# Where the stationary tiles of a split-fp32 decoder layer lie in SBUF: channel tiles 1056 bytes apart instead of 1024

## The chip, the cores and the metric

The kernel runs on the 8 cores of one Trainium2 chip. The time is device microseconds of the slowest core for one execution. The profiled execution was recorded on all eight cores; unless said otherwise a row is of core 0, the slowest.

## What is computed

One layer of a decoder over 1024 tokens of 1024 channels: a half-step SwiGLU, a combined input projection with sliding-window attention and a gated short convolution, cross attention into 256 memory tokens, a second half-step SwiGLU, and a final norm.

```python
for l in range(DEPTH):
    x = x + 0.5 * swiglu_ffn(rms_norm(x, ffn1_norm[l]), ffn1_w_gu[l], ffn1_w_down[l])
    h = rms_norm(x, mix_norm[l])
    q, k, v, c_pre, b_post, u, g_attn, g_conv = split_cols(h @ w_in[l], IN_WIDTHS)
    attn = sliding_window_gqa(q, k, v, positions, rel_bias, sinks[l])
    conv = b_post * short_conv(c_pre * u, conv_w[l])
    merged = jax.nn.sigmoid(g_attn) * attn + jax.nn.sigmoid(g_conv) * conv
    x = x + merged @ w_out[l]
    x = x + memory_cross_attention(rms_norm(x, xattn_norm[l]), rms_norm(mem, mem_norm[l]),
                                   xattn_wq[l], xattn_wkv[l], xattn_wo[l])
    x = x + 0.5 * swiglu_ffn(rms_norm(x, ffn2_norm[l]), ffn2_w_gu[l], ffn2_w_down[l])
return rms_norm(x, final_norm)
```

## The kernel before

Each core computes 128 tokens and, for the window, also the 128 before them in the first SwiGLU and in k and v. All weights are streamed from HBM as blocks of 128 partitions by 1024 values (512 KB) into the ring `raw` of eight slots. ScalarE rounds a block to fp32r (L868), VectorE makes the remainder (L1144), and both stand as a high and a low half in the ring `wsp` of six slots. Activations are split in the same way. One product is then three fp32r matmuls in `three` (L481 to L483): high by high, high by low, low by high. The activation part is the stationary operand, 128 by 128, and the weights stream as 512 columns.

The stationary operands are `hT` (the normed activations, transposed: two halves, eight channel tiles kt of 256 tokens; used by gate and up, k and v, q, gates, and the query and output projections of the cross attention), `actT` (the transposed SwiGLU product, used by `down`), `qT` (same place as `actT`, used by w_out) and `memhT`. In the keys of the memory (`mk`) the roles are exchanged: `wsp` is stationary and `memhT` streams 256 columns.

Each engine runs its own instruction list in the order in which the code is written, with semaphores between them; nothing is reordered by a scheduler. The stages in order are the first SwiGLU (`f` = 0, two token tiles, 11 chunks; a chunk is four gate-and-up blocks and two down blocks), k, v and q, the convolution inputs with attention between them, the gates, w_out, cross attention, and the second SwiGLU (`f` = 1, one token tile, 11 chunks).

The change is about addresses. SBUF tensors are laid one after another in each partition: `raw` 32 KB, `wsp` 48 KB, `xs` 8 KB, `hT` 16 KB, `memhT` 16 KB, a group of 15,520 bytes that holds `kmT`, `bias` of 16,448 bytes, the unused `gap`, and then an overlay that begins with `sil` and `act` (4 KB each) and `actT` (8 KB).

```python
GAP = 72
hT = sb("hT", [P, 2, DT, 2 * P], F32R)
sb("gap", [P, GAP])
```

So `hT` begins 57,344 bytes (56 times 1024) after `wsp`, and its channel tiles are 1024 bytes apart, its halves 8192. The overlay begins with the residue 512 modulo 1024 counted from `wsp`: the pieces between sum to 16,384 + 15,520 + 16,448 + 288 = 48,640 bytes = 47.5 times 1024. What a matmul streams from `wsp` always starts at a multiple of 2048 bytes of that ring.

Of the kernel before, what the change touches and what calls it, by code (L numbers as in the profile page):

```python
# [7 lines left out]
F32, F32R, BF16, I32 = mybir.dt.float32, mybir.dt.float32r, mybir.dt.bfloat16, mybir.dt.int32  # L8
ALU, ACT, AX = mybir.AluOpType, mybir.ActivationFunctionType, mybir.AxisListType
# [5 lines left out]
P = 128  # L15
D, S, F, M = 1024, 1024, 2816, 256
HALF = 512
DT, MT = D // P, M // P
# [9 lines left out]
CONV_TOK = P + TAPS - 1  # L28
# [80 lines left out]
GATE_BANK = {name: 4 + n % 3 for n, name in enumerate(GATES)}  # L109
MK_BANK = (6, 7, 6, 7, 6, 7, 6, 7)  # L110
GAIN_MEM = 4
GAP = 72

# [22 lines left out]
def hs(h):  # L138
    return slice(h * HALF, (h + 1) * HALF)
# [6 lines left out]
def build(nc, x, mem, memT, weights, consts, places, final_gain, out):  # L146
    with ExitStack() as ctx:
        def sb(name, shape, dt=F32):
            return ctx.enter_context(nc.sbuf_tensor(name, shape, dt))

        def sem(name):
            return ctx.enter_context(nc.semaphore(name))

        def overlay(*groups):

            size = lambda g: sum(int(np.prod(s[1:])) * (2 if d == BF16 else 4) for _, s, d in g)
            found, biggest = [], max(groups, key=size)
            for g in groups:
                if g is not biggest:
                    with ExitStack() as inner:  # L160
                        found += [inner.enter_context(nc.sbuf_tensor(*t)) for t in g]
            found += [ctx.enter_context(nc.sbuf_tensor(*t)) for t in biggest]
            byname = {t.name: t for t in found}
            return [byname[n] for g in groups for n, _, _ in g]
# [2 lines left out]
        raw = sb("raw", [P, RAW, BLOCK])  # L167
        wsp = sb("wsp", [P, SPLIT, 2, BLOCK], F32R)
        xs = sb("xs", [P, 2, D])
        hT = sb("hT", [P, 2, DT, 2 * P], F32R)  # L170
        memhT, gfin, result, ahead_memory = overlay([("memhT", [P, 2, DT, M], F32R)],
                                                    [("gfin", [P, D], F32), ("result", [P, D], F32),
                                                     ("ahead_memory", [P, 2, BLOCK], F32)])
# [8 lines left out]
            [("ahead_values", [P, 2, BLOCK], F32)])  # L182
        sb("gap", [P, GAP])
        (sil, act, actT, begin, hot, inrange, rep,
# [71 lines left out]
        hF_made, cu_made, tap0, tap1, conv_made, conv_turned = (  # L256
            sem(n) for n in ("hF_made", "cu_made", "tap0", "tap1", "conv_made", "conv_turned"))
# [40 lines left out]
        def laid(n, count):  # L298

            at = DT * P * SLICE + (n - HALVED) * P * BLOCK  # L300
            return weights[at:at + count * P * BLOCK].rearrange("(a p n) -> p a n", a=count, p=P)
# [43 lines left out]
        def channel(norm, kt):  # L345
            return DT * norm + kt + 1
# [19 lines left out]
        @block.sync  # L366
        def _(sp):
            def fetch(k):

                if k >= RAW:  # L370
                    n = RING[k - RAW]
                    if n in WHOLE:
                        sp.wait_ge(block_done, n + 1)
                    else:
                        sp.wait_ge(*lows(n))
                sp.dma_start(raw[:, k % RAW:k % RAW + 1, :], laid(RING[k], 1)).then_inc(raw_in[k % RAW], 16)

            def fetch_ahead(k):
                sp.wait_ge(block_done, END[("mk", 5)])
                n = 2 * AHEAD_PAIRS[k]  # L380
                sp.dma_start(ahead[:, 2 * k:2 * k + 2, :], laid(n, 2)
                             ).then_inc(ahead_in[k], 16)

            for kt in range(DT):
                sp.dma_start(first[:, kt, :], weights[kt * P * SLICE:(kt + 1) * P * SLICE].rearrange("(p n) -> p n", p=P)  # L385
                             ).then_inc(first_in[kt], 16)
            for k, n in enumerate(RING):
                fetch(k)
                if n == RAW - 1:
                    sp.dma_start(xs[:, :, :], x).then_inc(x_in, 16)  # L390
                if n in AHEAD_AT:
                    fetch_ahead(AHEAD_AT.index(n))
            sp.wait_ge(scaled_out[0], 1)
            sp.dma_start(out[:, hs(0)], result[:, hs(0)]).then_inc(out_done, 16)
            sp.wait_ge(out_done, 32)

        @block.gpsimd
        def _(pool):
            def distances(r):

                for g in range(4):
                    pool.dma_start(rep[32 * g:32 * g + 32, r % 2, :],  # L402
                                   bass.AP(rel_dram, (g * KEYS // 4 + r * KPR) * P, [[0, 32], [1, KPR * P]])
                                   ).then_inc(rep_in[r % 2], 16)

            pool.memset(ident[:, :], 0.0).then_inc(made_consts, 1)
            pool.memset(ones[:, :], 1.0).then_inc(made_consts, 1)
            pool.wait_ge(made_consts, 2)
            pool.affine_select(out=ident[:, :], in_=ident[:, :], compare_op=ALU.not_equal, fill=1.0,
                               base=0, pattern=[[-1, P]], channel_multiplier=1).then_inc(made_consts, 1)  # L410

            pool.wait_ge(high_made, 2)
            pool.dma_start(ipos[:, :], places).then_inc(pos_in, 16)
            pool.wait_ge(const_in, 16)
            pool.tensor_scalar(tabs[:, 0, :], tab, 1.0, 0.0, ALU.mult, ALU.add).then_inc(tab_high, 1)
            pool.wait_ge(tab_high, 1)
            pool.tensor_tensor(tabs[:, 1, :], tab, tabs[:, 0, :].bitcast(F32), ALU.subtract
                               ).then_inc(tab_ready, 1)

            pool.wait_ge(rel_made, 1)  # L420
            pool.dma_start(bass.AP(rel_dram, 0, [[P, P], [P * P, 2], [1, P]]),
                           near[:, :].rearrange("p (a q) -> p a q", a=2)).then_inc(rel_out, 16)
            pool.wait_ge(rel_out, 16)
            for r in range(2):
                distances(r)
            pool.wait_ge(high_made, MEM_AFTER)
            pool.dma_start(memtok[:, :, :], mem).then_inc(mem_in, 16)
            pool.dma_start(memx[:, :, :], memT).then_inc(mem_in, 16)

            for r in range(2, BIAS_ROUNDS):  # L430
                pool.wait_ge(hot_made, r - 1)
                distances(r)

            pool.wait_ge(h_low, channel(1, DT - 1))
            pool.tensor_tensor(hF[:, :, :], hT[:, 0, :, 2 * P - CONV_TOK:].bitcast(F32),
                               hT[:, 1, :, 2 * P - CONV_TOK:].bitcast(F32), ALU.add).then_inc(hF_made, 1)

            for i in range(DT):
                if i == 0:
                    pool.wait_ge(rbc_made, 2)  # L440
                    pool.tensor_tensor(rbc[:, :], rbc[:, :], rbc[:, :], ALU.mult).then_inc(rbc_squared, 1)
                    pool.wait_ge(rbc_squared, 1)
                pool.wait_ge(cu_copied, 2 * i + 2)
                if i >= 2:
                    pool.wait_ge(conv_made, i - 1)
                pool.tensor_tensor(cuv[:, i % 2, :], cuw[:, i % 2, 0, :], cuw[:, i % 2, 1, :], ALU.mult
                                   ).then_inc(cu_multiplied, 1)
                pool.wait_ge(cu_multiplied, i + 1)
                pool.tensor_tensor(cuv[:, i % 2, :], cuv[:, i % 2, :], rbc[:, 2 * P - CONV_TOK:], ALU.mult
                                   ).then_inc(cu_made, 1)  # L450
            for e in range(2):
                pool.wait_ge(gate_made[f"ga{e}"], 1)
                pool.wait_ge(att_scaled, e + 1)
                pool.tensor_tensor(att[:, e, :], att[:, e, :], ga, ALU.mult).then_inc(att_gated, 1)

            def fetch_home(name):
                k = 3 + HOMES.index(name)
                n = 2 * AHEAD_PAIRS[k]
                pool.dma_start(home[name][:, :, :], laid(n, 2)
                               ).then_inc(ahead_in[k], 16)  # L460

            pool.wait_ge(p_turned, PAIRS)
            fetch_home("bias")
            pool.wait_ge(xqk_done, 2)
            fetch_home("keys")
            pool.wait_ge(block_done, END[("mv", 1)])
            pool.dma_start(gfin[:, :], final_gain).then_inc(gfin_in, 16)
            fetch_home("memory")
            pool.wait_ge(xpv_done, 2)
            fetch_home("values")  # L470
            fetch_home("weights")

            pool.wait_ge(gfin_in, 16)
            pool.wait_ge(x_added, ADDED[3] + 1)
            pool.tensor_tensor(result[:, hs(0)], xs[:, 1, hs(0)], gfin[:, hs(0)], ALU.mult).then_inc(gained[0], 1)
# [1136 lines left out]
```

## Time and profile before

| | us |
|---|---|
| median of three runs (499.73, 500.46, 544.3) | 500.46 |
| profiled execution | 498.88 |
| its span on core 0 (other cores 495.6 to 496.8) | 497.1 |
| outside the span | 1.8 |
| TensorE matmuls busy | 484.9 |
| VectorE busy | 362.0 |
| ScalarE busy | 315.0 |
| mean granted TensorE clock, cores 0 to 7 | 0.995 to 0.999 |

A matmul's record overlaps with the next one's, since they are pipelined: what a matmul costs in a stream is the distance between two starts (called the pitch here), not the length of its record. "Idle before" in a group of instructions is the time in which the engine stood still just before them. The high run of 544.3 us is a disturbed one and is not compared with.

### The profile page before, as it was taken

To read this page: it belongs to the slowest core of one execution; us is meant where nothing else is said; L and a number is where in the kernel's file an instruction comes from. 1 tells how busy PE (TensorE), PEld (TensorE's weight loads), DVE (VectorE), ACT (ScalarE), POOL (GpSimd) and SP (SyncE) were. 2 spreads that over 40 slices of the span, in tenths; PEclk is the share of its full clock that TensorE was granted. 3 is DMA by queue.
4 is the path that set the end of the run, shared out by engine and by line. 5 is a ranking of instruction groups with operands and counts; after the bars stand their busy time and mean duration, and the time that the engine had idled before them with its cause. 6 is when DMAs were issued, how large, how long until landed. Compare 5 with 4: busy or idle time off the path is not lost.

```text
span 497.1 us, 8256 instructions; the slowest of 8 cores (495.6 to 497.1 us)
## 1 busy us (share of the span) xinstructions
PE 484.9 (98%) x2552; PEld 411.4 (83%) x2552; DVE 362.0 (73%) x463; ACT 315.0 (63%) x452; POOL 40.0 (8%) x72
## 2 busy tenths in 40 slices
PE   7899999999999999999999999999999999999994
PEld 6688888888888888988999888988888878888883
DVE  4679575876978677664335978985843979998983
ACT  5585444437535444574348898768764799888873
POOL 1003210111010000011121001200001000000001
PEclk9999999999999999999999999999999999999998
DMA  7997997745855767549587998999999999998951
GB/s 229 331 336 229 285 316 249 239 125 192 225 161 197 219 184 212 157 133 285 171 255 213 308 330 289 275 341 319 278 326 343 333 318 328 282 277 265 328 186 43
DMA packets 34874, 125.66 MB, mean 253 GB/s; under 512 B 4176, under 2 KB 4304, under 8 KB 34448
## 3 DMA queue, kind: packets, MB, share of 16 engines
q1 hardware_dynamic: 31632, 114.57, 72.5%
q0 software_dynamic: 2912, 10.23, 7.9%
q8 instruction: 22, 0.36, 0.3%
q10 hardware_dynamic: 288, 0.34, 0.2%
q14 instruction: 20, 0.16, 0.1%
HBM read 124.53 MB, written 0.59 MB: 252 GB/s over the span
## 4 chain that ended last, share of the span: by engine, by line
PE 92%; DMA 3%; ACT 2%; DVE 1%; SPq 1%; issue 1%; ACTq 0%; DVEq 0%
PE bank L481 26%; PE bank L483 26%; PE bank L482 26%; PE bank L522 6%; DMA raw<-in_weights 3%; PE bank L550 2%; PE bank L711 1%; PE bank L587 1%; ACT wsp L868 1%; PE bank L697 1%; SPq L385 1%; PE bank L605 1%; PE bank L686 1%; PE bank L816 1%; PE bank L797 1%
## 5 line engine op out<-in xcount | busy, mean ns | idle before, releaser
L868 ACT ACTIVATE wsp<-raw 128x1024 fp32r<-128x1024 f32 x188 | 196.1, 1059 | 94.1 <-PE bank L483 78.1
L1144 DVE TENSOR_TENSOR wsp<-raw,wsp 128x1024 fp32r<-128x1024 f32 x188 | 221.9, 1225 | 14.4 <-ACT wsp L868 13.2
L481 PE MATMUL bank<-wsp,hT 128*128 128x512 f32 x376 | 148.9, 396 | 3.9 <-DVE wsp L1144 2.3
L483 PE MATMUL bank<-wsp,hT 128*128 128x512 f32 x376 | 146.8, 390 | 0.0
L482 PE MATMUL bank<-wsp,hT 128*128 128x512 f32 x376 | 146.4, 389 | 0.0
L481 PEld LDWEIGHTS bank<-wsp,hT 128*128 128x128 f32 x376 | 70.6, 188 | 20.2 <-issue 6.5
L483 PEld LDWEIGHTS bank<-wsp,hT 128*128 128x128 f32 x376 | 70.6, 188 | 15.1
L482 PEld LDWEIGHTS bank<-wsp,hT 128*128 128x128 f32 x376 | 70.7, 188 | 13.8
L481 PE MATMUL bank<-wsp,actT 128*128 128x512 f32 x132 | 53.2, 403 | 0.0
L483 PE MATMUL bank<-wsp,actT 128*128 128x512 f32 x132 | 51.6, 391 | 0.0
L482 PE MATMUL bank<-wsp,actT 128*128 128x512 f32 x132 | 51.5, 390 | 0.0
L522 PE MATMUL bank<-hF,raw 128*128 128x130 f32 x256 | 30.0, 275 | 0.0
L483 PEld LDWEIGHTS bank<-wsp,actT 128*128 128x128 f32 x132 | 24.8, 188 | 5.5
L522 PEld LDWEIGHTS bank<-hF,raw 128*128 128x128 f32 x256 | 29.2, 190 | 0.1
L1305 DVE SCALAR_TENSOR_TENSOR act<-bank,rstd,sil 128x256 f32<-128x256 f32 x33 | 15.0, 481 | 19.1 <-ACT sil L932 18.7
L482 PEld LDWEIGHTS bank<-wsp,actT 128*128 128x128 f32 x132 | 24.9, 188 | 4.7
L481 PEld LDWEIGHTS bank<-wsp,actT 128*128 128x128 f32 x132 | 24.8, 188 | 4.6
L932 ACT ACTIVATE sil<-bank,rstd 128x256 f32<-128x256 f32 x33 | 14.4, 471 | 15.6 <-PE bank L483 15.6
L402 POOL DMA_DIRECT2D rep<-rel_dram x32 | 15.8, 501 | 83.1 <-DVE hot L1257 78.1
L1257 DVE SCALAR_TENSOR_TENSOR hot<-rep,held,inrange 128x1024 fp32r<-128x1024 bf16 x8 | 10.3, 1284 | 13.8 <-PE bank L587 13.7
L481 PE MATMUL bank<-memhT,wsp 128*128 128x256 f32 x64 | 18.5, 289 | 0.0
L483 PE MATMUL bank<-memhT,wsp 128*128 128x256 f32 x64 | 18.1, 283 | 0.0
(186 smaller groups left out, 529.3 us busy)
## 6 DMA issues: line engine op xcount, KB each, us to landing
raw<-in_weights SPq DMA_DIRECT2D x204, 512.0 KB, 7.5
begin<-in_weights SPq DMA_DIRECT2D x8, 384.0 KB, 7.7
ahead<-in_weights SPq DMA_DIRECT2D x3, 1024.0 KB, 12.1
rep<-rel_dram POOLq DMA_DIRECT2D x32, 64.0 KB, 6.0
xs<-in_x SPq DMA_DIRECT2D x1, 1024.0 KB, 18.3
begin<-in_mem POOLq DMA_DIRECT2D x1, 1024.0 KB, 11.7
begin<-in_memT POOLq DMA_DIRECT2D x1, 1024.0 KB, 16.7
ahead_bias<-in_weights POOLq DMA_DIRECT2D x1, 1024.0 KB, 12.4
```

Of the source, the lines that this page charges most:

```text
L385: sp.dma_start(first[:, kt, :], weights[kt * P * SLICE:(kt + 1) * P * SLICE].rearrange("(p n) -> p n", p=P)).then_inc(first_in[kt], 16)
L402: pool.dma_start(rep[32 * g:32 * g + 32, r % 2, :], bass.AP(rel_dram, (g * KEYS // 4 + r * KPR) * P, [[0, 32], [1, KPR * P]])).then_inc(re ...
L481: pe.matmul(o, lhs[0], rhs[0], start=start, stop=False)
L482: pe.matmul(o, lhs[0], rhs[1], start=False, stop=False)
L483: return pe.matmul(o, lhs[1], rhs[0], start=False, stop=stop)
L522: ins = pe.matmul(o[:, 0:CONV_TOK], come(block)[:, kt * P:(kt + 1) * P], hF[:, kt, :], start=kt == 0, stop=kt == DT - 1)
L550: ins = pe.transpose(turn_bank(f)[:, k * W + i * P:k * W + (i + 1) * P], act[:, c % 2, i, k * P:(k + 1) * P], ident[:, :])
L868: e.activation(wsp[:, slot(n), 0, :], come(n), ACT.Copy).then_inc(high_made, 1)
L932: e.activation(sil[:, c % 2, i, :], gu_bank(f, c, i)[:, 0:FC], ACT.Silu, scale=rstd[:, 3 if f else 0, t:t + 1]).then_inc(silu_done, 1)
L1144: e.tensor_tensor(wsp[:, slot(n), 1, :], come(n), wsp[:, slot(n), 0, :].bitcast(F32), ALU.subtract).then_inc(low_made, 1)
L1257: e.scalar_tensor_tensor(out=hot[:, :, :].rearrange("p k q -> p (k q)"), in0=rep[:, r % 2, :], scalar=lim[:, 1:2], in1=inrange[:, :], op0= ...
L1305: e.scalar_tensor_tensor(out=act[:, c % 2, i, :], in0=gu_bank(f, c, i)[:, FC:], scalar=rstd[:, 3 if f else 0, t:t + 1], in1=sil[:, c % 2, ...
```

## The change

The channel tiles of `hT` get a step of 264 values (1056 bytes) in place of 256 (1024 bytes), and the low half begins 8704 bytes after the high half (8 times 1056, and 256 more) in place of 8192. The tensor grows by 1024 bytes, so all that lies behind it moves by 1024; `gap` shrinks by 256 bytes, so the overlay with `actT` and `qT` moves by 768. Because rows of `hT` now have room behind them, the two operands of `hF` get their end written out. Instructions, their order, their shapes and their waits are the same on every engine.

```diff
-GAP = 72
+GAP = 8
+H_STEP, H_PART = 2 * P + 8, 64
...
-        hT = sb("hT", [P, 2, DT, 2 * P], F32R)
+        hT_room = sb("hT_room", [P, 2, DT * H_STEP + H_PART], F32R)
+        hT = hT_room[:, :, 0:DT * H_STEP].rearrange("p a (k q) -> p a k q", k=DT)
...
-            pool.tensor_tensor(hF[:, :, :], hT[:, 0, :, 2 * P - CONV_TOK:].bitcast(F32),
-                               hT[:, 1, :, 2 * P - CONV_TOK:].bitcast(F32), ALU.add).then_inc(hF_made, 1)
+            pool.tensor_tensor(hF[:, :, :], hT[:, 0, :, 2 * P - CONV_TOK:2 * P].bitcast(F32),
+                               hT[:, 1, :, 2 * P - CONV_TOK:2 * P].bitcast(F32), ALU.add).then_inc(hF_made, 1)
```

## Rows read from the trace of the kernel before

**Rows 1.** The page: span, busy time and share of each engine.

```profile
span 497.1 us, 8256 instructions; the slowest of 8 cores (495.6 to 497.1 us)
PE 484.9 (98%) x2552; PEld 411.4 (83%) x2552; DVE 362.0 (73%) x463; ACT 315.0 (63%) x452; POOL 40.0 (8%) x72
```

**Rows 2.** Busy time by stretch: length, five engines, clock, DMA share, GB/s.

```profile
0.00:34.00 34.00, 29.81 (x136) 23.94 (x136) 20.31 (x35) 21.00 (x32) 2.50 (x10) 1.00 0.92 296
34.00:192.00 158.00, 158.00 (x751) 132.02 (x750) 120.77 (x156) 77.15 (x94) 17.68 (x35) 1.00 0.73 220
192.00:300.00 108.00, 108.00 (x736) 97.21 (x735) 64.69 (x91) 69.35 (x132) 12.04 (x19) 1.00 0.76 232
300.00:325.00 25.00, 25.00 (x155) 22.46 (x155) 23.87 (x25) 18.41 (x24) 3.09 (x2) 1.00 0.94 282
325.00:404.00 79.00, 77.70 (x396) 65.37 (x394) 53.03 (x72) 56.88 (x85) 3.42 (x5) 1.00 0.98 323
404.00:491.00 87.00, 86.39 (x388) 70.36 (x388) 77.58 (x84) 70.45 (x86) 0.82 (x1) 1.00 0.83 260
```

**Rows 3.** Groups of instructions by form: busy us, mean ns, idle before.

```profile
L481 PE MATMUL bank<-wsp,hT 128*128 128x512 f32 x376 | 148.9, 396 | 3.9 <-DVE wsp L1144 2.3 <-DVE wsp L1195 1.6
L483 PE MATMUL bank<-wsp,hT 128*128 128x512 f32 x376 | 146.8, 390 | 0.0
...
L481 PE MATMUL bank<-wsp,actT 128*128 128x512 f32 x132 | 53.2, 403 | 0.0
...
L481 PE MATMUL bank<-wsp,qT 128*128 128x512 f32 x16 | 6.2, 390 | 0.0
```

**Rows 4.** Timeline of TensorE, second SwiGLU, settled stream on `hT`.

```profile
404.24 0.39 PE L482 MATMUL bank<-wsp,hT 128*128 128x512 f32 x1
404.47 0.39 PE L483 MATMUL bank<-wsp,hT 128*128 128x512 f32 x1
404.69 0.39 PE L481 MATMUL bank<-wsp,hT 128*128 128x512 f32 x1
...
406.96 0.39 PE L482 MATMUL bank<-wsp,hT 128*128 128x512 f32 x1
```

**Rows 5.** Timeline of TensorE, keys of the memory: 256 columns streamed.

```profile
203.46 0.28 PE L481 MATMUL bank<-memhT,wsp 128*128 128x256 f32 x1
...
204.30 0.28 PE L482 MATMUL bank<-memhT,wsp 128*128 128x256 f32 x1
```

**Rows 6.** Timeline: fp32 (not fp32r) matmuls of 256 columns in the cross scores.

```profile
365.07 1.89 PE L797 MATMUL bank<-kmT,xqT 128*128 128x256 f32 x8
```

**Rows 7.** Timeline of TensorE after four transposes: the stream before it settles.

```profile
448.11 0.48 PE L481 MATMUL bank<-wsp,actT 128*128 128x512 f32 x1
448.43 0.40 PE L482 MATMUL bank<-wsp,actT 128*128 128x512 f32 x1
448.66 0.40 PE L483 MATMUL bank<-wsp,actT 128*128 128x512 f32 x1
448.90 0.40 PE L481 MATMUL bank<-wsp,actT 128*128 128x512 f32 x1
...
450.51 0.39 PE L482 MATMUL bank<-wsp,actT 128*128 128x512 f32 x1
```

**Rows 8.** Timeline of the weight loads: start and length, the same stretch.

```profile
448.90 0.19 PEld L482 LDWEIGHTS bank<-wsp,actT 128*128 128x128 f32 x1
449.13 0.19 PEld L483 LDWEIGHTS bank<-wsp,actT 128*128 128x128 f32 x1
```

**Rows 9.** Busy time by stretch of the instructions that touch `hT` alone.

```profile
34.00:192.00 158.00, 98.81 (x428) 79.47 (x426) 0.00 (x0) 0.00 (x0) 0.00 (x0) 1.00 0.73 220
192.00:300.00 108.00, 43.67 (x180) 33.07 (x180) 3.32 (x8) 3.14 (x8) 2.44 (x1) 1.00 0.76 232
404.00:491.00 87.00, 54.83 (x234) 43.67 (x234) 0.00 (x0) 0.00 (x0) 0.00 (x0) 1.00 0.83 260
```

**Rows 10.** Waits: engine and line, releaser, us in total, times, longest.

```profile
ACT wsp L868 <- PE bank L483: 79.7, 83, 3.0
ACT wsp L868 <- DMA raw<-in_weights: 14.5, 16, 3.9
DVE wsp L1144 <- ACT wsp L868: 13.2, 12, 3.2
```

**Rows 11.** The chain that ended last: one stretch of the convolution inputs.

```profile
236.85 3.58 PE bank L522 x32
```

## The prediction

> **What bounds the kernel now.** I read the page's busy times first: TensorE's matmuls cover 484.9 of 497.1 us, VectorE 362.0, ScalarE 315.0 [rows 1]. The stretches say the same of each stage: from 34 to 300 us TensorE has no pause at all, and in the second SwiGLU it is busy for 86.4 of 87 us while VectorE works 77.6 [rows 2]. The other engines wait for it and not it for them: ScalarE stood still for 79.7 us until a matmul had released a slot of `wsp`, but for 14.5 us until a weight block had landed [rows 10]. Before `hT` matmuls TensorE was idle for 3.9 us in all [rows 3]. So the time is the number of matmuls times their pitch. Only two stretches have something else close behind: the first 34 us (DMA share 0.92, TensorE idle for 4 us) and 300 to 404 us (0.94 and 0.98) [rows 2].
>
> The pitch is what this change can reach, so I took it from the timeline. In a settled stream on `hT` there are 12 pitches from 404.24 to 406.96 us, 2.72 us, so 226.7 ns each [rows 4]. With 256 columns it is 7 pitches from 203.46 to 204.30, 0.84 us, 120 ns [rows 5]. The 256 columns between the two cost 106.7 ns, so 512 columns cost 213.3 ns (2.4 GHz, granted clock 1.00 in rows 2), and **13.3 ns of each fp32r matmul are not columns**. In the fp32 matmuls of the cross scores this rest is smaller: 8 matmuls in 1.89 us with a record of 0.38 at the end leave 7 pitches of 215.7 ns; a column takes twice as long there, so 256 columns are the same 213.3 ns and the rest is 2.4 ns [rows 6]. It looks as if in fp32r the full-rate stream is held up by something that also goes on. What goes on is the load of the next weights: it starts with the matmul and lasts 0.19 us of its 0.23 [rows 7, 8]. Both read SBUF, and the change moves one of the two against the other.
>
> There is a second sign. After other work the pitch is not 226.7 at once: from 448.43 to 450.51 there are 9 pitches in 2.08 us, 231.1 ns, with single ones near 240 [rows 7]; later it settles. Same tiles, same residues, so the rest depends on how the two reads meet in time.
>
> **The change part by part.** It adds, removes and reorders no instruction, DMA or wait, so there is nothing to price but addresses.
>
> *Residues.* Counted from `wsp`, modulo 1024, the stationary tiles of `hT` are now at 0 or 512 (first or second token tile). Afterwards channel tile kt is shifted by 32 kt, so 0 to 224 bytes. The low half lies 8704 bytes on, which is 8.5 times 1024: 512 past the high one's residue, not 256 (256 is only what is added beyond eight tiles). `actT` and `qT` go from 512 to 256. `memhT` moves by exactly 1024 and keeps its residue. What is streamed doesn't move.
>
> *The 512 of the low half.* In the first SwiGLU stationary tiles at 0 and at 512 alternate; in the second nearly all `hT` tiles are at 512. If 512 mattered, the two would differ: in rows 4 (tiles at 512) the pitch is 226.7; for the first SwiGLU, L481, L482 and L483 share one mean length of 389 to 396 ns over all 376 [rows 3], and the keys of the memory, with `wsp` as the stationary tile, have the same rest of 13.3 ns [rows 5]. I cost it at 0.
>
> *The 32 kt of the high and low tiles.* No fp32r row of the trace has such an offset. The bounds: at best the rest falls from 13.3 ns to the 2.4 ns of rows 6, that is 10.9 ns less a matmul; at worst each matmul stays at the 0.24 us that rows 7 show once, 13.3 ns more. The nearest rows are those of the convolution inputs, whose streamed tiles lie 520 bytes apart and so at eight different residues: 32 matmuls of 130 fp32 columns in 3.58 us are 111.9 ns each, against 108.3 ns for the columns [rows 11], a rest of 3.6 ns, about that of rows 6, which have no such spread. That speaks for no effect, though at half the column rate. I take 0.
>
> *`actT` and `qT` by 256.* Same bounds, for 396 + 48 matmuls (132 and 16 for each of three lines) [rows 3]. I take 0.
>
> *How many matmuls count.* `hT` is in 3 times 376 = 1128 matmuls [rows 3]. In the stretches where TensorE alone decides stand 428 + 180 + 234 = 842 [rows 9]. The other 286 are in the two stretches with a busy DMA queue; I count half, 143. So 1 ns of pitch on `hT` is 0.99 us, and on `actT` and `qT` 0.44 us. A gain in the second SwiGLU would use up VectorE's 9.4 us of slack there only if it were over 10%, so it counts in full.
>
> *The rest.* `hF` is made once by GpSimd from the same number of elements; writes into `hT` by ScalarE and VectorE keep their contiguous runs of 128 or 256 values. Both are 0, and both are off the path.
>
> The sum: 498.9 us for the profiled execution plus 0, and 500.5 us on the scale of the median (the profiled execution is 1.6 us under it; the span is 1.8 us under the execution).
>
> The Trainium skill's page "TensorE: Matmul & The Clock Gate" (Part 2: What happens when you issue a matmul) says that TensorE has two independent SBUF read ports, so that loading the next weights takes no read bandwidth from the running matmul. By that rule residues can't matter and the sum is 0, as taken. But the same page (Back-to-back issue gap) gives 512 columns a gap of N / 2.4 + 2.5 = 215.8 ns at full clock, and this trace has 226.7: the two rules together leave 10.9 ns unexplained in each of some 1600 matmuls here. Were the page's gap reached on `hT` after the change, the sum would be that of the first rival.
>
> **The rivals.** *Relief.* The load and the stream meet at the same residue in every product today; spread residues part them, and the rest of 13.3 ns shrinks. For it: fp32r has a rest that fp32 hasn't, and its size varies [rows 4, 6, 7]. Against: the rest is the same for `hT`, and for `wsp` as the stationary tile. In full on `hT` it is 10.9 x 0.99 = 10.7 us, 489.8 us; with `actT` and `qT` another 4.8, 485.0 us. In part, at half of it on `hT`, 495 us, which I take for this case.
>
> *The stream never settles.* The pitch falls to 226.7 only after some ten matmuls in which the load meets the stream in the same way. With a residue that changes at every channel tile, thus every three or six matmuls, it is thrown off each time and stays at the 231.1 ns of rows 7: 4.4 x 0.99 = 4.4 us, 504.9 us; with `actT` and `qT` at that pitch too 506.9 us. It passes 2% (10 us) only from 10 ns a matmul on, a pitch of 237; at 240 throughout it is 13.1 us, 513.6 us. This is the case on the slower side.
>
> *The change isn't what it says.* The low half sits at 512, which existing tiles share, so only the 32 kt are new for it; were the offset of the halves meant to be what helps, nothing happens: 500.5 us, the forecast's own time.
>
> **How the numbers follow.** No effect beyond 1.5 us: 0.44 (the changed residue in name only is in it). Relief 0.30, of which 0.08 beyond 2%. Unsettled stream 0.26, of which 0.06 beyond 2%. The predicted time is that of the likeliest, 500.5 us; its own range is 499 to 502. For 8 in 10 the range takes in partial relief and the unsettled stream with `actT`: 490 to 508 us; left out are relief on all tiles and a pitch above 233 throughout. Within 2% (10 us), which is about what a measurement of this kernel can tell from no change, lie 0.86; faster 0.08; slower 0.06.
>
> **What the profile after would show.** If I am right, 12 settled pitches on `hT` again take 2.72 us in both SwiGLUs, and after transposes they take the same few matmuls to get there. Relief would show as a pitch under 226 ns on `hT` in the first SwiGLU (with ScalarE's wait for TensorE shorter than 79.7 us), the unsettled stream as pitches that jump at every third or sixth matmul. A different pitch on `down` alone would say that the 256 bytes of `actT` did it. What would make me wrong is that the reads meet by address at a grain finer than 512 bytes, which no row of before can show.

## The result, and the profile after

The changed kernel takes 503.36 us (median of 503.21, 503.36 and 503.44) against 499.58 us before (median of four, 498.70 to 500.46): the ratio is **1.0077, 95% interval 1.0058 to 1.0096**, so it is slower by 0.8%. That is within the 2% and inside the wide range of 490 to 508 us, but outside the 499 to 502 us of the likeliest case, and not without effect as forecast. The interval is 0.2% to either side, much finer than the 2% that the prediction took a measurement to tell. (Here and below, executions in which a die had a lower granted clock, 528 to 570 us, are left out on both sides.)

The page's first lines after, which answer to [rows 1]:

```profile
span 501.7 us, 8256 instructions; the slowest of 8 cores (499.9 to 501.7 us)
...
PE 489.5 (98%) x2552; PEld 411.9 (82%) x2552; DVE 362.2 (72%) x463; ACT 314.7 (63%) x452; POOL 39.9 (8%) x72
```

The span grew by 4.6 us and TensorE's busy time by 4.6 us; VectorE, ScalarE and GpSimd are within 0.3 us of where they were. So the time came in on TensorE itself. Rows of the changed kernel are of core 4, its slowest. The timeline of TensorE in the first SwiGLU (start, length, line; L483 to L485 are the old L481 to L483):

```profile
105.70 0.39 PE L484 MATMUL bank<-wsp,hT_room 128*128 128x512 f32 x1
105.93 0.40 PE L485 MATMUL bank<-wsp,hT_room 128*128 128x512 f32 x1
106.17 0.40 PE L483 MATMUL bank<-wsp,hT_room 128*128 128x512 f32 x1
...
108.49 0.39 PE L484 MATMUL bank<-wsp,hT_room 128*128 128x512 f32 x1
```

Twelve pitches are 2.79 us, 232.5 ns, where [rows 4] have 2.72 us, 226.7 ns. In the second SwiGLU, the stage from which the forecast had taken its rows:

```profile
414.95 0.40 PE L483 MATMUL bank<-wsp,hT_room 128*128 128x512 f32 x1
415.19 0.39 PE L484 MATMUL bank<-wsp,hT_room 128*128 128x512 f32 x1
...
417.75 0.40 PE L483 MATMUL bank<-wsp,hT_room 128*128 128x512 f32 x1
417.98 0.40 PE L484 MATMUL bank<-wsp,hT_room 128*128 128x512 f32 x1
```

Twelve pitches, from 414.95 to 417.75, are 2.80 us. The groups by form (busy us, mean ns) show that it is `hT` and not `actT` or `qT`; they answer to [rows 3]:

```profile
L483 PE MATMUL bank<-wsp,hT_room 128*128 128x512 f32 x376 | 150.4, 400 | 4.4 <-DVE wsp L1146 2.6 <-DVE wsp L1197 1.8
L485 PE MATMUL bank<-wsp,hT_room 128*128 128x512 f32 x376 | 148.4, 395 | 0.0
...
L483 PE MATMUL bank<-wsp,actT 128*128 128x512 f32 x132 | 52.9, 401 | 0.0
...
L483 PE MATMUL bank<-wsp,qT 128*128 128x512 f32 x16 | 6.2, 390 | 0.0
```

L485 on `hT` goes from 390 to 395 ns and from 146.8 to 148.4 us; `actT` goes from 53.2 to 52.9 us and `qT` stays at 6.2. By stretch, the instructions on `hT` alone, against [rows 9]:

```profile
34.00:192.00 158.00, 101.41 (x430) 79.76 (x428) 0.00 (x0) 0.00 (x0) 0.00 (x0) 1.00 0.72 219
```

That is 101.41 us for 430 matmuls where there were 98.81 for 428. ScalarE waited 82.5 us for a slot of `wsp`, where [rows 10] have 79.7.

```profile
ACT wsp L870 <- PE bank L485: 82.5, 78, 3.0
```

For the runs below I also give a mean over all eight cores of every start-to-start distance of a 512-column matmul on `hT` that is under 260 ns (the longer ones are restarts after a wait or other work). Before it is 227.6 ns, after 232.1: 4.5 ns, and on 1128 matmuls 5.1 us. For `actT` it is 228.3 and 228.0 ns.

The same distances show the price channel tile by channel tile. In the second SwiGLU there are 64 series of 24 matmuls in a row over all cores (eight channel tiles, three matmuls each). Before, the mean pitches of the first three are 226.7, 226.6 and 226.7 ns. After, they are 226.7, 226.7 and 235.0: the first two run while tiles of channel tile 0, still at distance 0, are loaded, and the third while the first tile at distance 32 is loaded. The 20 that follow are between 225.9 and 237.6.

### The profile page after: what moved, and what is told of

Its sections match the earlier page's. It is cut to its first block, busy times and chain, and to the rows that moved or that the text cites. A ratio compares the mean times of both kernels' runs of the same rounds, so it can differ in the third digit from the quotient of the medians.

```text
span 501.7 us, 8256 instructions; the slowest of 8 cores (499.9 to 501.7 us)
## 1 busy us (share of the span) xinstructions
PE 489.5 (98%) x2552; PEld 411.9 (82%) x2552; DVE 362.2 (72%) x463; ACT 314.7 (63%) x452; POOL 39.9 (8%) x72
## 4 chain that ended last, share of the span: by engine, by line
PE 93%; DMA 3%; ACT 1%; DVE 1%; issue 1%; SPq 1%; ACTq 0%; DVEq 0%
PE bank L483 26%; PE bank L485 26%; PE bank L484 26%; PE bank L524 6%; DMA raw<-in_weights 3%; PE bank L552 1%; PE bank L713 1%; PE bank L589 1%; SPq L387 1%; PE bank L699 1%; DVE wsp L1146 1%; PE bank L607 1%; PE bank L688 1%; PE bank L818 1%; PE bank L799 1%
## 5 line engine op out<-in xcount | busy, mean ns | idle before, releaser
L483 PE MATMUL bank<-wsp,hT_room 128*128 128x512 f32 x376 | 150.4, 400 | 4.4 <-DVE wsp L1146 2.6
L485 PE MATMUL bank<-wsp,hT_room 128*128 128x512 f32 x376 | 148.4, 395 | 0.0
L484 PE MATMUL bank<-wsp,hT_room 128*128 128x512 f32 x376 | 148.0, 394 | 0.0
L483 PEld LDWEIGHTS bank<-wsp,hT_room 128*128 128x128 f32 x376 | 70.7, 188 | 22.0 <-issue 6.7
L485 PEld LDWEIGHTS bank<-wsp,hT_room 128*128 128x128 f32 x376 | 70.5, 188 | 16.6
L484 PEld LDWEIGHTS bank<-wsp,hT_room 128*128 128x128 f32 x376 | 70.7, 188 | 15.4
L483 PE MATMUL bank<-wsp,actT 128*128 128x512 f32 x132 | 52.9, 401 | 0.0
L485 PE MATMUL bank<-wsp,actT 128*128 128x512 f32 x132 | 51.6, 391 | 0.0
L485 PEld LDWEIGHTS bank<-wsp,actT 128*128 128x128 f32 x132 | 24.8, 188 | 5.3
L483 PEld LDWEIGHTS bank<-wsp,actT 128*128 128x128 f32 x132 | 24.8, 188 | 4.5
L483 PE MATMUL bank<-memhT,wsp 128*128 128x256 f32 x64 | 18.5, 289 | 0.0
L485 PE MATMUL bank<-memhT,wsp 128*128 128x256 f32 x64 | 18.1, 283 | 0.0
```

Source lines behind the costliest of these rows:

```text
L483: pe.matmul(o, lhs[0], rhs[0], start=start, stop=False)
L484: pe.matmul(o, lhs[0], rhs[1], start=False, stop=False)
L485: return pe.matmul(o, lhs[1], rhs[0], start=False, stop=stop)
```

## The experiments

All vary addresses only, and instructions stay as they are, so a time can be read as pitch. "Moved" tiles are counted from the kernel before, and "Measured" times are medians. "Distance" is the start of a stationary tile less the start of the streamed tile in `wsp`, modulo 256.

| run | what lies where | hT, 12 pitches near 106 us | hT, mean ns | ratio to before, 95% interval |
|---|---|---|---|---|
| before | hT at 0 | 2.72 | 227.6 | 1 |
| after | hT at 32 kt | 2.79 | 232.1 | 1.0077 (1.0058 to 1.0096) |
| e1 | actT moved by 256 | 2.72 | 227.6 | 1.0004 (0.9994 to 1.0013) |
| e2 | hT at 32 | 2.79 | 233.1 | 1.0104 (1.0085 to 1.0122) |
| e3 | low half at 32 | 2.79 | 233.0 | 1.0098 (1.0082 to 1.0114) |
| e4 | low half moved by 256 | 2.72 | 227.6 | 1.0008 (0.9998 to 1.0018) |
| e5 | hT at 16 | 2.80 | 230.9 | 1.0063 (1.0038 to 1.0088) |
| e6 | hT at 64 | 2.80 | 233.3 | 1.0104 (1.0088 to 1.0121) |
| e7 | hT at 128 | 2.79 | 232.5 | 1.0081 (1.0066 to 1.0096) |
| e8 | hT at 192 | 2.75 | 229.3 | 1.0030 (1.0020 to 1.0041) |
| e9 | hT at 0, actT at 224 | 2.72 | 227.6 | 1.0032 (1.0016 to 1.0048) |
| e10 | hT at 224 | 2.80 | 233.2 | 1.0089 (1.0063 to 1.0115) |
| e11 | hT at 240 | 2.74 | 228.1 | 0.9999 (0.9986 to 1.0012) |
| e12 | hT at 32 kt, no extra 256 | 2.79 | 232.1 | 1.0085 (1.0067 to 1.0103) |

**e1: the transposed activations alone.**

```diff
-GAP = 72
+GAP = 8
```

> GAP = 8 alone: actT and qT at 256 modulo 1024 from wsp in place of 512, hT as before. My theory, that a pitch settles at 226.7 ns for any residue as long as consecutive weight loads keep the same one: down's settled pitch stays 226.7, hT's too, 499 to 501 us, at most 0.5 us under before since the stream after transposes settled a little faster in the changed kernel. Rival, the 256 bytes of actT are what cost: 502 to 503.5 us.

Measured 500.24 us against 500.16. `hT` has 227.6 ns, `actT` 228.6 (before 228.3). The 256 bytes cost nothing that can be measured, and the rival falls.

**e2: a constant distance.** This was to tell whether a changing residue or the residue itself costs.

```diff
+        hT_room = sb("hT_room", [P, 4160], F32R)
+        hT = hT_room[:, 8:8 + 2 * DT * 2 * P].rearrange("p (a k q) -> p a k q", a=2, k=DT)
```

> hT's channel tiles 1024 bytes apart as before, but the whole tensor 32 bytes further on, so every hT tile has the residue 32 (or 544) from what is streamed; actT at 512, memhT moved by 256. My theory, it is the change of residue from load to load that costs: hT settles at 226.7 ns, 499.5 to 501 us. Rival, it is the distance from the streamed tile itself: hT's pitch is above 229 ns throughout, 502 us or more.

Measured 505.00 us against 500.16, with a pitch of 233.1 ns, longer than the 232.1 of the change itself (in time the two intervals overlap). My theory fell: the residue was the same in every load, and the stream never came down to 226.7 ns. The timeline (TensorE, same stretch) shows where it stayed:

```profile
105.82 0.39 PE L483 MATMUL bank<-wsp,hT_room 128*128 128x512 f32 x1
106.05 0.40 PE L484 MATMUL bank<-wsp,hT_room 128*128 128x512 f32 x1
106.28 0.40 PE L482 MATMUL bank<-wsp,hT_room 128*128 128x512 f32 x1
106.51 0.40 PE L483 MATMUL bank<-wsp,hT_room 128*128 128x512 f32 x1
106.75 0.40 PE L484 MATMUL bank<-wsp,hT_room 128*128 128x512 f32 x1
...
108.61 0.40 PE L483 MATMUL bank<-wsp,hT_room 128*128 128x512 f32 x1
```

In this stretch the pitches are in turn 235, 232, 235, 231 ns and so on, until the series ends.

**e3 and e4: the low half alone**, by 32 and by 256 bytes.

```diff
+        hT_room = sb("hT_room", [P, 4160], F32R)
+        hT = hT_room[:, 0:2 * (DT * 256 + 8)].rearrange("p (a n) -> p a n", a=2)[:, :, 0:DT * 256].rearrange("p a (k q) -> p a k q", k=DT)
```

(e4 has 4224 and 64 in place of 4160 and 8.)

> hT's channel tiles 1024 bytes apart, the low half alone 32 bytes further on, so that the loads of a product have the residues 0, 0, 32. My theory: the stream on hT doesn't settle although channel tiles keep their residue, pitch 228 to 233 ns, 501.5 to 505 us. Rival, only the step of the channel tiles matters (or the distance): 226.7 ns and 500 us.

> As the one before with 256 bytes in place of 32 for the low half (actT then lies at 768, memhT at 512). My theory with a period of 256 or less: settles at 226.7 ns, 500 us. With a period of 512 or more: it doesn't settle, 228 to 233 ns, 502 to 505 us. The transposed activations change by 256 in either, which e1 prices.

e3 measured 504.90 us, e4 500.71 us (ratio 1.0008, no difference). With 32 bytes the matmul that runs while the low tile at distance 32 is loaded has a mean pitch of 238 ns. The two that run while a high tile at 0 is loaded have 229 ns (right after it) and 232 ns, so the disturbance reaches beyond the one load. With 256 bytes all three are at 227.3 to 228.1 ns, as before. So 256 bytes on is the same place.

**e5 to e8: the distance in steps.** The edit is that of e2 with 4, 16, 32 and 48 in place of 8.

> As e2, which fell the other way (505.0 us, hT at 233.1 ns with a constant distance of 32 bytes), but 16 bytes. New theory: the distance between stationary and streamed tile modulo 256 sets the pitch, and only 0 lets the stream settle at 226.7 ns. Then hT is at 229 to 235 ns here too and the time 502 to 506 us. Rival, lines of 32 bytes or more are what is told apart: 16 bytes is like 0, 226.7 ns and 500 us.

> All hT tiles 64 bytes further on. New theory: 229 to 235 ns, 502 to 506 us. Rival, the period is 64 bytes or less: 226.7 ns and 500 us.

> All hT tiles 128 bytes further on. New theory with a period of 256: 229 to 235 ns, 502 to 506 us. Rival, a period of 128: 226.7 ns and 500 us. Second rival, reads that are farthest apart disturb each other least: under 224 ns on hT and 497 us or less.

> All hT tiles 192 bytes further on, 64 before the next multiple of 256. New theory: as for 64, 229 to 235 ns and 502 to 506 us. Rival, what counts is which read runs ahead of the other, so that this side differs from the 64 of the other: under 224 ns, 498 us or less.

Measured 502.96, 505.99, 504.68 and 502.03 us, the kernel before 500.81 us beside them. 64 and 128 came as the new theory had it; 192 is at the lower edge of what it said (229.3 ns; 502.03 us). 16 bytes is split: 232.4 ns in the mean of the first SwiGLU, but 227.9 in the second. Two stretches of the first SwiGLU of e5, 2.72 and 2.80 us for twelve pitches:

```profile
50.18 0.39 PE L484 MATMUL bank<-wsp,actT 128*128 128x512 f32 x1
50.41 0.39 PE L482 MATMUL bank<-wsp,hT_room 128*128 128x512 f32 x1
...
53.13 0.39 PE L482 MATMUL bank<-wsp,hT_room 128*128 128x512 f32 x1
...
105.74 0.39 PE L483 MATMUL bank<-wsp,hT_room 128*128 128x512 f32 x1
...
108.54 0.39 PE L483 MATMUL bank<-wsp,hT_room 128*128 128x512 f32 x1
```

And one of the second SwiGLU:

```profile
429.82 0.39 PE L482 MATMUL bank<-wsp,hT_room 128*128 128x512 f32 x1
430.05 0.39 PE L483 MATMUL bank<-wsp,hT_room 128*128 128x512 f32 x1
...
432.54 0.39 PE L482 MATMUL bank<-wsp,hT_room 128*128 128x512 f32 x1
```

Twelve pitches are 2.72 us. So each series of `hT` matmuls has one of two pitches. Of the 237 series of at least 15 pitches on all cores of e5, 115 end at under 227.5 ns and 122 at over 232, and none lies between (mean of the last twelve pitches but for the final three, which other work can disturb). Which one it is goes with how the series starts. All 72 that take over from the `actT` stream (at distance 0) without a break, as at 50.41 us, run at the short pitch: 8 of them in the first SwiGLU, with its two alternating token tiles, and 64 in the second. Of those that start after a break or other work, 74 of 77 in the first SwiGLU and 12 of 16 in the second keep the long one. At distance 0 (the kernel before) the stream comes down after a break too: of its 236 series of this length none ends at over 232, and 217 end at under 227.5. No run varies the start alone, so that it decides is read from these counts and not shown by an experiment. Of the distances so far, none has a shorter pitch than 0.

**e9: which of the two addresses counts.** 32 unused bytes ahead of `wsp`, and 32 fewer in `gap`.

```diff
-GAP = 72
+GAP = 64
...
+        sb("pad", [P, 8])
         wsp = sb("wsp", [P, SPLIT, 2, BLOCK], F32R)
```

> The kernel before with 32 unused bytes ahead of wsp and 32 fewer in gap: wsp, hT and memhT move together, so their distance stays 0 at other addresses; actT and qT keep their addresses, and their distance becomes 480, that is 224 modulo 256. Theory (the distance counts): hT settles at 226.7 ns as before, and down (396 matmuls) leaves it, by e8 to about 229 ns; 500 to 502 us. Rival (the address of the stationary tile counts): hT goes to 233 ns as in e2, actT stays; 504 to 506 us.

Measured 502.45 us against 500.56. Timeline of TensorE on `hT`, whose address moved and whose distance did not:

```profile
105.73 0.39 PE L482 MATMUL bank<-wsp,hT 128*128 128x512 f32 x1
...
108.45 0.39 PE L482 MATMUL bank<-wsp,hT 128*128 128x512 f32 x1
```

and on `actT`, whose address did not move and whose distance did:

```profile
98.33 0.40 PE L482 MATMUL bank<-wsp,actT 128*128 128x512 f32 x1
98.57 0.39 PE L483 MATMUL bank<-wsp,actT 128*128 128x512 f32 x1
...
101.13 0.40 PE L482 MATMUL bank<-wsp,actT 128*128 128x512 f32 x1
```

`hT`: 2.72 us for 12 pitches, 226.7 ns. `actT`: 2.80 us, 233.3 ns; over all cores its mean goes from 228.3 to 232.9, and that of `qT` from 227.2 to 233.3. It is the distance between the two tiles that counts. `raw` didn't move, so the distance from it doesn't. The size for `actT` was off (229 expected, 233 measured), which e10 explains: 224 isn't between 192 and 0 in effect.

**e10 and e11: just under 256.** The edit of e2 with 56 and 60 in place of 8.

> All hT tiles 224 bytes further on, 32 short of the next multiple of 256. From the series so far (0: 226.7, 32: 233.1, 64: 233.3, 128: 232.3, 192: 229.2 ns) falling towards 226.7: 226 to 229 ns, 500 to 502 us. Rival, the best distance is not 0 but just under 256: below 226 ns, 498 to 499.5 us.

> All hT tiles 240 bytes further on. As for 224: 226 to 228 ns and 500 to 501 us; the rival, a best distance just under 256, gives below 226 ns and 497 to 499.5 us.

Measured 505.54 us and 500.71 us (before 500.56). 224 costs as much as 32 (233.2 ns), and as much as the 480 of `actT` in e9, which is 256 more. My interpolation, at most 229 ns, missed it by 4 ns. 240 is at 228.1 ns and equal to before in time; its series, too, have one of two pitches, 226.7 or 228.5. So distances are good at 0 and 240, split at 16, in part good at 192, and bad at 32, 64, 128 and 224. It is no slope towards a best distance elsewhere.

**e12: the step alone.**

```diff
-GAP = 8
-H_STEP, H_PART = 2 * P + 8, 64
+GAP = 72
+H_STEP, H_PART = 2 * P + 8, 0
```

> The changed kernel without the 256 bytes of H_PART and with GAP = 72 as before: the low half lies 8448 bytes on, that is 256 past the high one's distance instead of 512, and actT at 0. What is left of the change is the 32 kt. Theory (distance modulo 256, spread over 0 to 224 by the step): hT near 232 ns, 503 to 504.5 us, as the whole change. Rival, the low half's place matters: away from 232 ns by 2 ns or more and 2 us off.

Measured 503.13 us against 498.98, ratio 1.0085 (the change itself 1.0077), `hT` at 232.1 ns as in the changed kernel. The 1056 bytes are the whole effect.

No version beats the kernel before: of the twelve layouts the best are equal to it within their intervals (e1, e4, e11).

## Why the prediction was right in its range and wrong in its step

The 500.5 us, "no effect", missed, and so did its own 499 to 502 us. The wide range held because it had been drawn to take in a rival, and that rival's time came near for a reason that was in part wrong.

**What bounds the kernel** held: 4.5 ns more in the pitch of 1128 matmuls came out as 3.8 us of time (503.36 less 499.58). That is 0.84 us a nanosecond, where the sum had 0.99; in e2, 5.5 ns gave 4.8 us, 0.88. The interval of the ratio allows 0.6 to 1.1 for the change and 0.8 to 1.1 for e2, so the runs don't contradict 0.99, nor can they tell how much of it was hidden.

**The 512 of the low half, and the 256 of `actT`, at 0:** held. e12, with the low half at 256 in place of 512, has the same pitch as the change, and e4 shows that 256 is like 0; e1 shows that the 256 of `actT` cost nothing.

**The 32 kt at 0:** this step failed. I had taken it from [rows 11], fp32 matmuls whose streamed tiles lie at eight residues and show a rest of only 3.6 ns. But 520 bytes is 8 more than 512, so modulo 256 these eight residues lie within 56 bytes of each other, and by the sizes in the code none is 0: the row doesn't compare a tile at distance 0 with others. And it is another kind of matmul: each fp32 matmul of the program stands as two in the trace (256 records for 128 matmuls at L522), each at half the column rate. Which of the two hides the price there is open, since no run moved these tiles against each other. The other end of the evidence, the rest of 13.3 ns that fp32 doesn't have [rows 5, 6], was read and then not weighed enough. What the runs put in its place: at a distance of 0 modulo 256 the pitch comes down to 226.7 ns, and at 32, 64, 128 or 224 it stays at 232 to 233. The step of 1056 bytes spreads the eight channel tiles over 0 to 224, so most of them are at bad distances: 232.1 ns. It was a price of 4.5 ns a matmul, put at nothing.

**The rival that came true** is the unsettled stream. Its pitch, 231.1 ns from [rows 7], was near (232.1), and its 504.9 us is 1.5 us above the measured 503.4. But its reason was wrong in part: I had thought a stream is thrown off by a residue that changes from tile to tile. e2 and e6, with one residue for all, have a longer pitch than the change (233.1 and 233.3 ns against 232.1), so nothing needs to change; a constant bad distance keeps the stream unsettled. [Rows 7] showed a mean of 231 ns, single pitches of 224 to 236 (the 240 of the prediction came from rounded starts), for some ten matmuls after other work. I read that as the stream before load and stream fall into step; e2 shows a distance at which they don't.

**Relief** fell. No distance tried gives less than the 226.7 ns of 0. Why 13.3 ns remain even there stays open: every matmul here has a load beside it, and none without was made.

The Trainium skill's page "TensorE: Matmul & The Clock Gate" (Part 2: What happens when you issue a matmul) says that the two SBUF read ports are independent and that loading the next tile's weights doesn't take read bandwidth from the running matmul. This case's runs don't bear that out for fp32r: in e9 the same matmul on `actT`, with the same instructions, goes to 233.3 ns when the streamed tile moves by 32 bytes. The page's gap of N / 2.4 + 2.5 ns (Back-to-back issue gap) agrees with the 215.7 ns of the fp32 matmuls of [rows 6] if each of their 256 columns is counted twice, N = 512; the fp32r matmuls of 512 columns have 226.7 ns at best.

The mechanism below the distance is inferred, not shown. That the two reads meet in parts of SBUF that repeat every 256 bytes fits e2 to e4 and e9, but the cost neither rises nor falls steadily from 0 to 240, and the two pitches at 16 suggest that it also matters how the two meet in time.

## What to carry to other kernels

Where fp32r matmuls follow each other closely, try the stationary tiles at the same residue modulo 256 as what is streamed, with tile steps at multiples of 256 bytes: of the distances tried here none was better. A padding of 32 bytes in each tile, meant to spread the tiles, costs 0.8% here. Before you argue from a row that an operand's address is free, look whether that row streams at the full rate, and whether it holds both a good and a bad case. And where a rest per instruction is unexplained and one form has it and another not, count it against "no effect" in the chances.

## What the runs showed of the hardware that I had not expected

- The pitch of a 512-column fp32r matmul depends on where the next stationary tile lies against the streamed tile: 226.7 ns settled (227.6 in the mean) at 0 modulo 256; in the mean 233.1 at 32, 233.3 at 64, 232.5 at 128, 229.3 at 192, 233.2 at 224, 228.1 at 240.
- It isn't the address of either alone: moving both by 32 bytes leaves 226.7 ns (e9).
- At a bad distance the pitches form a pattern that repeats (235, 232, 235, 231 in e2), and don't come down within a series of 47.
- At 16 bytes a series runs at about 226.7 ns or at about 233.3 from start to end, and nothing between; every one that took over without a break from a stream at distance 0 ran at 226.7 (e5, 72 of 72).
